# Mask add moved to TensorE, probability copy moved to ScalarE, and ranking moved by one slot

## The diff under test

Where there is a sink, which is only in the banded attention of the prompt, PE adds the mask: a second matmul with the identity as weights and the mask as the moving operand accumulates on the scores in the same bank. VectorE's mask add goes. The copy of the turned probabilities goes from VectorE to ScalarE, which does that of unit u-1 behind the exponential of unit u. In the mixers of both layers the ranking of a head, the numbering of keys and the gate of the next tile are done behind the last dot of a run of eight instead of behind the first dot of the next run; two of them (slots 84 and 88) now both lie at slot 87.

```diff
--- before.py
+++ after.py
@@ -555,7 +555,7 @@
     names = "scores_ps bias_ready probs_ready probsT_ps probsT_ready out_ps out_free dve_step"
     S_sc, S_bias, S_pr, S_ptps, S_pt, S_ops, S_ofree, S_dve = [sem(tag + n) for n in names.split()]
     sink = sink_of is not None
-    PER = sum(len(u["masks"]) + (4 if sink else 2) for u in units)
+    PER = sum(4 if sink else len(u["masks"]) + 2 for u in units)
 
     def all_rounds(eng, name, body):
 
@@ -590,7 +590,11 @@
                 if u % (U // sets) == 0:
                     prep["ready"](pe, sets * i + u // (U // sets))
 
-                pe.matmul(score_bank(u)[:, 0:un["n"]], un["q"], un["k"], start=True, stop=True).then_inc(S_sc, 1)
+                b, masks = score_bank(u), un["masks"] if sink else []
+                last = pe.matmul(b[:, 0:un["n"]], un["q"], un["k"], start=True, stop=not masks)
+                for cols, mask in masks:
+                    last = pe.matmul(b[:, cols], prep["ident"], mask, start=False, stop=True)
+                last.then_inc(S_sc, 1)
 
             def values(u):
                 keys = units[u]["keys"]
@@ -624,7 +628,16 @@
                     nc.scalar.activation(esink[:, u:u + 1], sink_of(i, u), ACT.Exp, bias=bias[:, u:u + 1])
                 nc.scalar.activation(probs[u % SB][:, 0:un["n"]], score_bank(u)[:, 0:un["n"]], ACT.Exp,
                                      bias=bias[:, u:u + 1], scale=scale, accum_out=total[:, u:u + 1]).then_inc(S_pr, 1)
+                if sink and u:
+                    turn(i, u - 1)
                 amid(u)
+            if sink:
+                turn(i, U - 1)
+
+        def turn(i, u):
+            wait_apart(act, S_ptps, i * U + u + 1, prep["settled"])
+            nc.scalar.copy(probsT[u % 2][:, 0:units[u]["n"]], turned_bank(u)[:, 0:units[u]["n"]]).then_inc(S_pt, 1)
+
         all_rounds(act, "act", body)
 
     def dve_body(dve):
@@ -636,7 +649,7 @@
             def biases(u):
                 un, b = units[u], score_bank(u)
                 dve.wait_ge(S_sc, i * U + u + 1)
-                for cols, mask in un["masks"]:
+                for cols, mask in [] if sink else un["masks"]:
                     ch.step(nc.vector.tensor_tensor(b[:, cols], b[:, cols], mask, ALU.add))
                 ch.step(nc.vector.tensor_reduce(top[:, u:u + 1], b[:, 0:un["n"]], AX_X, ALU.max))
                 if sink:
@@ -656,8 +669,9 @@
             for u, un in enumerate(units):
                 if u + 2 < U:
                     biases(u + 2)
-                dve.wait_ge(S_ptps, i * U + u + 1)
-                nc.vector.tensor_copy(probsT[u % 2][:, 0:un["n"]], turned_bank(u)[:, 0:un["n"]]).then_inc(S_pt, 1)
+                if not sink:
+                    dve.wait_ge(S_ptps, i * U + u + 1)
+                    nc.vector.tensor_copy(probsT[u % 2][:, 0:un["n"]], turned_bank(u)[:, 0:un["n"]]).then_inc(S_pt, 1)
                 if u:
                     outputs(u - 1)
             outputs(U - 1)
@@ -1750,15 +1764,14 @@
                 if at == MIX_AT - 1 and 1 <= t <= NTP:
                     add(t - 1, mod[0][:, 2 * D:3 * D], P)
                 if t + 1 < (NT if latent is None else NTP):
-                    if 16 <= at < 16 + 8 * PH and at % 8 == 0:
-                        rank(t + 1, at // 8 - 2)
-                    if at == 80:
+                    if 15 <= at < 15 + 8 * PH and at % 8 == 7:
+                        rank(t + 1, at // 8 - 1)
+                    if at == 79:
                         key_numbers(t + 1, 0)
-                    if at == 84:
+                    if at == 87:
                         key_numbers(t + 1, 1)
-                    if at == 88:
                         number(t + 1)
-                    if at == 96:
+                    if at == 95:
                         gate(t + 1)
                 if latent is not None:
                     for k in latent_steps(now):
```

## The computation

```python
def sink_attention(q, k, v, mask, sinks):
    s = jnp.einsum('nqkgd,nskd->nkgqs', q, k).astype(jnp.float32) * SWA_SCALE
    s = jnp.where(mask[:, None, None], s, NEG_INF)
    sink = jnp.broadcast_to(sinks.astype(jnp.float32).reshape(1, SWA_KV_HEADS, SWA_GROUP, 1, 1),
                            s.shape[:-1] + (1,))
    p = jax.nn.softmax(jnp.concatenate([s, sink], axis=-1), axis=-1)[..., :-1]
    return jnp.einsum('nkgqs,nskd->nqkgd', p.astype(v.dtype), v)

# peer(): 512 prompt rows, 64 sample rows, 8 heads, 16 experts of each head
    s_top, i_top = lax.top_k(s, PEER_TOPK)
    ...
    best_s, best_pos = lax.top_k(cand_s, PEER_TOPK)
    ...
        u = u_tab[e_b]
        act = jax.nn.gelu(jnp.einsum('td,thkd->thk', x_b, u), approximate=False)
        return jnp.einsum('thk,thkd->td', g_b * act, v_tab[e_b])
```

## The kernel as it stood

| what | value |
|---|---|
| median of 3 runs | 4906.57 us |
| the profiled execution: its own time, its span | 4905.43 us, 4903.6 us |
| PE busy | 3832.6 us (78%) |
| VectorE (DVE) busy | 2567.6 us (52%) |
| ScalarE (ACT) busy | 984.1 us (20%) |
| GpSimd (POOL) busy | 2460.8 us (50%) |
| DMA | 1381.48 MB, mean 282 GB/s |
| banded attention of the prompt | from about 2785 to 2976 us of the span |

### One profiled run, no edit

One profiled execution on the slowest core, in us unless ns is written; L12 is line 12 of the kernel. 1 busy time (PEld: TensorE's weight loads), 2 busy tenths in 40 slices (PEclk: granted clock), 3 DMA queues, 4 the chain that ended last, 5 costly groups with the idle time before them and its releaser, 6 DMA issues. The chain is left out here.

```text
span 4903.6 us, 41721 instructions
## 1 busy us (share of the span) xinstructions
PE 3832.6 (78%) x11081; PEld 1862.0 (38%) x11081; DVE 2567.6 (52%) x6419; ACT 984.1 (20%) x2613; POOL 2460.8 (50%) x2407
## 2 busy tenths in 40 slices
PE   3378886999999999778776886694777777777776
PEld 0144543444444454335222454362333333333322
DVE  1115447675666565447641364277665555645643
ACT  0012211333334343111110131011111111111111
POOL 0010000777777777676771000003777777777775
PEclk8689888999999999889787855897988889988888
DMA  9500012999999999999994001124999999999998
GB/s 345 186 6 0 35 55 67 390 381 383 390 367 381 396 385 357 361 382 356 366 395 163 5 0 47 49 58 178 409 403 409 409 399 409 401 409 409 402 409 319
DMA packets 509378, 1381.48 MB, mean 282 GB/s; under 512 B 84466, under 2 KB 176691, under 8 KB 508276
## 3 DMA queue, kind: packets, MB, share of 16 engines
q0 software_dynamic: 331776, 1208.11, 63.0%
q1 hardware_dynamic: 176996, 170.89, 10.9%
q10 hardware_dynamic: 432, 0.44, 0.0%
HBM read 1374.86 MB, written 6.09 MB: 282 GB/s over the span
## 5 line engine op out<-in xcount | busy, mean ns | idle before, releaser
L1897 PE MATMUL bank<-px_rows,px_d 128*128 128x512 f32 (+1 forms) x2304 | 1315.9, 655 | 514.9 <-DMA px_rows<-in_peer_v,px_experts 488.4
L1557 POOL DMA_INDIRECT px_rows<-in_peer_u,px_experts x1152 | 1198.8, 1041 | 796.6 <-DVE px_experts L1635 401.9
L1557 POOL DMA_INDIRECT px_rows<-in_peer_v,px_experts x1152 | 1210.3, 1051 | 414.8 <-issue 295.4
L1898 PE MATMUL bank<-px_rows,px_d 128*128 128x512 f32 (+1 forms) x2304 | 1259.0, 630 | 0.0
L1591 DVE SCALAR_TENSOR_TENSOR px_rows<-px_rows,bank 128x1024 f32<-128x1024 f32 x576 | 683.5, 1219 | 606.8 <-DMA px_rows<-in_peer_u,px_experts 598.6
L1897 PEld LDWEIGHTS bank<-px_rows,px_d 128*128 128x128 f32 (+1 forms) x2304 | 434.7, 201 | 1079.0 <-issue 1002.9
L1591 DVE SCALAR_TENSOR_TENSOR px_rows<-px_rows,h 128x1024 f32<-128x1024 f32 x576 | 689.4, 1223 | 260.2 <-DMA px_rows<-in_peer_u,px_experts 253.7
L1898 PEld LDWEIGHTS bank<-px_rows,px_d 128*128 128x128 f32 (+1 forms) x2304 | 457.4, 199 | 640.2 <-issue 640.2
L1790 ACT ACTIVATE px_d<-ident,px_coef 128x128 f32<-128x128 f32 x1024 | 346.5, 393 | 983.0 <-DVE px_coef L1601 975.1
L1387 PE MATMUL bank<-pk_hT,pk_w 128*128 128x512 f32 x512 | 230.0, 603 | 0.0
L1672 DVE TENSOR_REDUCE px_ntop<-bank 128x1 f32<-128x512 f32 (+1 forms) x72 | 46.0, 639 | 319.2 <-PE bank L1920 318.9
(11 more groups left out here) (354 smaller groups left out, 4100.3 us busy)
## 6 DMA issues: line engine op xcount, KB each, us to landing
mr_w<-in_w_mod SPq DMA_DIRECT2D x24, 2048.0 KB, 20.0
px_room<-in_cache_mla_ckv SPq DMA_DIRECT2D x256, 128.0 KB, 5.6
px_rows<-in_peer_u,px_experts POOLq DMA_INDIRECT x1152, 8.6
px_rows<-in_peer_v,px_experts POOLq DMA_INDIRECT x1152, 8.8
pk_w<-in_peer_w_q SPq DMA_DIRECT2D x32, 512.0 KB, 3.7
px_room<-in_peer_w_q SPq DMA_DIRECT2D x16, 512.0 KB, 12.4
mod_prompt<-mod_rows SPq DMA_DIRECT2D x4, 1536.0 KB, 6.3
sp_w<-in_swa_w_qkv SPq DMA_DIRECT2D x1, 6144.0 KB, 18.9
```

What stands on the lines that cost most here:

```text
L1557: pool.indirect_dma_start(row_buf[n % RING][:], None, table, offset(ap=experts[:, slot:slot + 1], axis=0)).then_inc(landed[n % RING], 16)
L1897: pe.matmul(bank[0][0:m, :], d[:, 0:m], v[:, 0:512], start=first, stop=last)
L1898: pe.matmul(bank[1][0:m, :], d[:, 0:m], v[:, 512:D], start=first, stop=last).then_inc(S_vf, 1)
```

## Forecast, written ahead of the run

The prediction took PE, full at 1.2 GHz, to bound the banded attention and full DMA engines the mixers. From 4907 us, 58 more for the mask matmuls less 3 for the ranking made 4962 us, range 4868 to 4978.

## Timing with the edit

Slower: a run takes 0.85% more time than it did.

After the change the kernel takes 4947.84 us, the median of 4 runs (4938.51 to 4959.76), against 4907.96 us before. The medians differ by 39.9 us. The ratio as estimated from the runs is 1.0085, interval 1.0069 to 1.01: slower by about 42 us, 34 to 49 us by the interval. The profiled execution took 4959.76 us, with a span of 4958.0 us.

The account below looks back on a forecast made before the run.

Parts of the forecast that it names:

- The direction and the range: Whole kernel: slower by over 0.2% at chance 0.59, within 0.2% at 0.06; 4962 us forecast, range 4868 to 4978 us.
- both clock levels: TensorE in the banded attention: granted 1.2 GHz as before, forecast 4962 us, or lifted to 2.4 GHz, near 4873 us.
- The bound: Banded attention: PE busy 19.57 and VectorE 16.39 of 20 us; relieving VectorE helps only if it alone sets the pace.
- The size of the added work: Mask matmuls on PE in the banded attention: 48 units by 1.2 us and 16 short ones by 0.7, 69 us.
- What is given back: Banded attention: some 10 us of waits on VectorE go, leaving about 58 us more.
- room for the copy: Banded attention: ScalarE, busy 5.78 us of 20, can take the copy from VectorE.
- The ranking: Mixers: ranking keeps its work and moves by one dot; DMA engines are full, so a gain of 3 us, no more.
- The other side: Banded attention: denser PE stream gets 2.4 GHz, a unit takes 2.0 us, kernel near 4873 us; faster by over 0.2%: 0.35.
- the 0.59 of a 20 us window: Banded attention before the change: granted clock briefly above 0.50, taken as support for a denser PE stream getting 2.4 GHz.

## Afterwards

### Why the prediction was right, and which sizes were off

The main cause of the outcome is that TensorE sets the pace of the banded attention, at a granted clock of 0.50 (1.2 GHz), and that the change gives it 64 more float32 matmuls, the mask adds. The stage grew from 189.3 to 235.2 us. With the mask alone put back on VectorE the stage fell from 235.2 to 184.2 us and the kernel to 4893.81 us; with the mask left on PE but in bfloat16, where it holds PE for 0.19 us in place of 1.01, the stage fell to 188.1 us and the kernel to 4901.72 us. The kernel with the whole change took 4947.84 us, the kernel before it 4904.72 us (27 runs).

- **The direction and the range.** The prediction gave 0.59 to a slower kernel, and the kernel is slower, at the clock and by the matmuls that it named. Its range, 4868 to 4978 us, is 110 us wide and holds both clock levels, so that the time lies in it says little by itself.

- **The bound.** The prediction said that PE and VectorE are both close to full and that work taken from VectorE helps only if VectorE alone sets the pace. With the mask on PE this held. VectorE's busy time in the stage falls by 39.4 us, 124.77 to 85.37 us, and its waits in front of the mask add and the row maximum grow from 32.9 us for the scores to 109.3 us for the mask matmul. With the copy put back on VectorE the stage was 236.8 us, no shorter. With the mask left on VectorE the "only" was too strong. There the copy's move took the stage from 189.0 us (the ranking moved alone) to 184.2 us, although PE's busy time stayed the same (162.35 and 162.49 us): PE's idle time fell from 26.65 to 21.71 us. So an engine close to full still waited on the other now and then.

- **The size of the added work.** The prediction counted 1.2 us for a wide mask matmul and 0.7 us for a short one, 69 us in all. That was too much. The two records of a matmul show 1.22 us together, but they overlap what follows: from start to start the wide mask holds PE for 1.01 us and the short one for 0.59, which makes, as an estimate from these starts, 48 x 1.01 + 16 x 0.59 = 57.9 us. PE's busy time in the stage grew by 53.7 us. A unit was forecast at 3.6 us, up from 2.5; the one read in the trace takes 3.47, up from 2.52, so it grew by 0.95 us. (Two sums of the prediction are off by little: 3.6 less 2.5 is 1.1, where it counts 1.2, and 69 less 10 is 59, where it writes 58.)

- **What is given back.** The prediction set 10 us for waits on VectorE that go. PE's idle time in the stage fell by 7.8 us, from 26.4 to 18.6; 10.8 us of what is left are the waits at the start of the four rounds. The stage's net growth is 53.7 - 7.8 = 45.9 us; the forecast was 58. The forecast time, 4962 us, lay 14 us above the measured one; 12 us of that lie in this stage, and the mis-sized term is the mask, 69 us where the starts give 57.9.

- **ScalarE.** The prediction said that it has room for the copy. It has: it is busy 81.64 us of 235.2. The prediction gave the copy's move no gain of its own. Beside a mask on VectorE it has one, the 4.8 us of stage told under the bound; beside the mask on PE it is worth 1.6 us.

- **The ranking.** The prediction counted a gain of 3 us, as the DMA engines set the pace of the mixers. The move alone measured a ratio of 0.9993, interval 0.9984 to 1.0002: 3 us fits, and so does none. The DMA share is 0.99 to 1.01 in the two mixers of both kernels.

- **The other side.** The prediction gave 0.35 to a faster kernel, by a lift of the clock to 2.4 GHz with a denser stream on PE. It did not come: with PE busy for 20.00 us of 20, as from 2860 to 2900 us, the granted clock stayed 0.50. What the change would do at the upper level was not tried.

### What to carry to other kernels

Before work is moved to another engine, see that the receiver has time for it at the clock that it really gets in that stage: read the granted clock and the busy time of that stretch, not of the whole kernel. The addition on TensorE in float32 cost nearly as much as the product of the same width, here 1.01 us against 1.15 for 256 columns at 1.2 GHz, and more than twice the 0.43 us that VectorE took for it. In bfloat16, for a mask whose values it holds well enough, it cost a fifth of that, 0.19 us; here even this was no gain over VectorE (a stage of 188.1 us against 184.2). And where a change has several parts, measure them apart: here two of three parts gained 0.24% together and the third cost more than four times as much.

### What the runs showed of the hardware that was not expected

A PE that is busy all the time need not get its upper clock, and one that stands still may have it. At the start of a round PE turns the keys and queries in 20 transposes; these windows of 1.5 us are from the kernel after (us, busy of PE, PEld, DVE, ACT and POOL, PEclk, DMA share, GB/s):

```profile
2851.00:2852.50 1.50, 1.50 (x9) 1.25 (x8) 0.00 (x0) 0.00 (x0) 0.00 (x0) 0.50 0.00 0
2852.50:2854.00 1.50, 1.26 (x8) 0.83 (x6) 0.00 (x0) 0.20 (x1) 0.06 (x1) 0.72 0.00 0
2854.00:2855.50 1.50, 0.00 (x0) 0.00 (x0) 0.00 (x0) 1.50 (x4) 1.32 (x2) 1.00 0.00 0
2855.50:2857.00 1.50, 0.55 (x3) 0.43 (x3) 0.00 (x0) 0.81 (x2) 0.00 (x0) 0.92 0.00 0
2857.00:2858.50 1.50, 1.50 (x4) 0.86 (x4) 0.62 (x3) 0.00 (x0) 0.00 (x0) 0.50 0.00 0
```

The clock rises at the end of the transposes, is 1.00 while PE waits for ScalarE's copies, and is back at 0.50 soon after the scores begin. The prediction read the 0.59 of a 20 us window with a round's start as a sign that a denser stream might lift the clock. In the kernel before, that window (2880 to 2900 us) holds this stretch, with 2 us in which PE does nothing and has 1.00:

```profile
2882.00:2884.00 2.00, 1.36 (x7) 0.76 (x5) 0.00 (x0) 0.60 (x2) 0.46 (x1) 0.53 0.00 0
2884.00:2886.00 2.00, 0.00 (x0) 0.00 (x0) 0.00 (x0) 1.92 (x4) 0.93 (x2) 1.00 0.00 0
2886.00:2888.00 2.00, 1.32 (x6) 0.89 (x6) 1.22 (x5) 0.09 (x1) 0.00 (x0) 0.82 0.00 0
```

Over 0.50 these three windows hold 2 x 0.03, 2 x 0.50 and 2 x 0.32 us of lift, so more than half of it was granted to an idle engine. In the first round of the kernel before, only the transposes precede the rise: PE waits for 15 us, the clock is 0.50 at the end of the wait and through the transposes, and 0.85 in the microsecond in which they end (2788 to 2789 us).

By contrast the first layer's prompt attention, in the kernel before, has 1.00 in stretches with less of PE busy:

```profile
384.00:386.00 2.00, 0.76 (x3) 0.07 (x1) 0.00 (x0) 1.25 (x3) 0.75 (x2) 1.00 0.00 0
...
390.00:392.00 2.00, 1.71 (x11) 1.33 (x11) 1.76 (x7) 0.00 (x0) 0.00 (x0) 1.00 0.00 0
...
420.00:440.00 20.00, 16.53 (x69) 11.50 (x70) 9.94 (x35) 5.97 (x19) 1.04 (x4) 0.74 0.00 0
440.00:460.00 20.00, 14.39 (x73) 8.25 (x72) 10.71 (x40) 5.17 (x16) 1.49 (x4) 1.00 0.00 0
```

It came into that stage at 1.00 and kept it for most of the stage, with falls (0.74 in one of the windows of 20 us); the banded attention began at 0.50 behind the wait of 15 us. What keeps the one up and the other down was not settled by these runs.
